# RMS norms by ScalarE's square root and VectorE's reciprocal in a two-block transformer kernel

## The chip, the core and the metric

The kernel runs on one core of a Trainium2 chip. The core has a matrix engine (TensorE; PE for its matmuls and PEld for its weight loads in the rows), VectorE (DVE), ScalarE (ACT), GpSimd (POOL) and SyncE (SP). Each works through its own list of instructions in order, and they meet only through semaphores. The metric is the time of one execution in microseconds, as the median of repeated runs of the same program.

## The reference, cut to what matters

The program computes two blocks one after the other on 512 tokens of width 1024. The first has two layers, each a mixer (convolution and a recurrence over 64-token chunks) and a feed-forward part, and takes 256 context tokens along. The second has attention and a mixture of 32 experts. What the change touches is the RMS norm ahead of each part:

```
def rmsnorm(x, g):
    xf = x.astype(jnp.float32)
    y = xf * lax.rsqrt(jnp.mean(xf * xf, axis=-1, keepdims=True) + RMS_EPS)
    return (y * g).astype(x.dtype)

def modulate(h, shift, scale):
    return h * (1.0 + scale) + shift

# first block, per layer
ux = modulate(rmsnorm(x, norm1_g[l]), sh1, sc1) @ w_in[l]
uc = modulate(rmsnorm(ctx, norm1_g[l]), csh1, csc1) @ w_in[l]
...
x = x + gt2 * swiglu(modulate(rmsnorm(x, norm2_g[l]), sh2, sc2), ffn_wg[l], ffn_wu[l], ffn_wd[l])
...
return rmsnorm(x, final_g)
# second block
h = modulate_2(rms_norm(x, g_attn[l]), sh1, sc1)
hc = modulate_2(rms_norm(ctx, g_attn[l]), csh1, csc1)
...
x = x + gt2 * moe_ffn(modulate_2(rms_norm(x, g_ffn[l]), sh2, sc2), ...)
return rms_norm(x, g_final)
```

## The kernel before, in words

The activations lie in SBUF as `xt`, features on the 128 partitions, in 8 tiles (k = 0 to 7) of 783 columns: 256 context tokens, a gap of 15, and 512 tokens of x. `parts(with_ctx)` gives the pieces that an elementwise step is cut into: 512 columns of x and, where the context takes part, another instruction for its 256 columns. Nothing plans the order of the work: each engine's program is written out by hand, and the semaphore waits in it set what runs when.

One norm goes like this, across four engines:

1. ScalarE squares the 8 tiles (`squares`, L2171), VectorE adds them up (`add_square`, L1414).
2. TensorE multiplies the sum by a 128x128 matrix of 1/1024 (`mean_square`, L796 to L807), so that each partition of a PSUM bank holds the mean square of each token. It raises `product_ready_act`.
3. ScalarE's `norm` (L2174) waits for that, takes the logarithm of mean + eps from PSUM into `rs` (L2182), raises and waits for `product_read_act`, and takes exp(-0.5 times it) in place (L2186). It raises `std_ready`.
4. VectorE's `norm` (L1417) waits for `std_ready` (L1420) and multiplies each tile of x by the gain and by `rs` into `ht` (L1426; L1423 for the last norm of the first block, which writes `xt`).
5. ScalarE adds the shift tile by tile (L2191), and TensorE's next product starts, or VectorE splits the tiles into parts for it (L1805 to L1819).

ScalarE's functions need their table in place. The compiler puts an ACT_TABLE_LOAD ahead of an instruction whose function the present table lacks. If two semaphores are waited for ahead of it, the first wait may end up on the load itself.

The `norm` pair is used seven times. The first block has four norms with a layer (first and second norm of layers 0 and 1) and a final one, the second block has two. The names used below, in order of time: A (layer 0, first), C (layer 0, second), D (layer 1, first), E (layer 1, second), F (the first block's final one), G (second block, before attention), H (second block, before the experts). A, C, D and G have the context along, E, F and H have not. A, D and G also wait for `modulated`, the gain and shift of their layer. An eighth norm, at the end of the program (L2598 to L2601), has its own code and isn't changed.

Other instructions that share the places: before D VectorE clears two buffers (`clear_pads`, L1433 and L1434) and only then comes to its norm. Between F and G ScalarE computes two exponentials of the attention's lambda (L2583), the first thing after the second block's inputs are in. After H, in `routing`, ScalarE copies the transposed tokens from PSUM (L2510, with a tiny copy of a one-column tile `junk` as a signal, L2512) and then takes the exponential of the top-4 logits (L2514), for which VectorE waits at L1998.

```
2182  ins = fn(f(rs), halves(j)[b], ACT.Ln, bias=EPS)
2186  ins = fn(f(rs), f(rs), ACT.Exp, scale=-0.5)
1420  dve.wait_ge(std_ready, w.next(std_ready))
1434  dve.memset(tmp, 0.0).then_inc(zeroed, 1)
2514  fn(expv, expv, ACT.Exp).then_inc(top_exp, 1)
2583  fn(lam[:, 2:4], lam[:, 0:2], ACT.Exp).then_inc(lam_exp, 1)
```

Of the kernel before, what the change touches and what calls it, by code (L numbers as in the profile page):

```python
# [9 lines left out]
ACT = mybir.ActivationFunctionType  # L10
# [29 lines left out]
EPS, LN_EPS, GN_EPS = 1e-6, 1e-5, 64e-5  # L40
# [172 lines left out]
def build(nc, ins, out):  # L213

    ctx = ExitStack()
    with ctx:
        def sb(name, cols, parts=P):
            return ctx.enter_context(nc.sbuf_tensor(name, [parts, cols], F32))[:, :]
# [7 lines left out]
        def sem(name):  # L226
            return ctx.enter_context(nc.semaphore(name))
# [10 lines left out]
        rs = sb("rs", W)  # L238
        mark, junk = sb("mark", 1), sb("junk", 1)
# [91 lines left out]
        def V(name, i=0, n=None):  # L331
            o, c = VOFF[name]
            return vec[:, o + i:o + i + (n or 1)]
# [20 lines left out]
        dve_chain = sem("dve_chain")  # L354
# [7 lines left out]
        std_ready = sem("std_ready")  # L362
# [127 lines left out]
        def xs(t):  # L490
            return t[..., XO:XO + SEQ]
# [7 lines left out]
        def parts(with_ctx):  # L499

            return ((xs, 0), (cs, 1)) if with_ctx else ((xs, 0),)
# [8 lines left out]
        def halves(j):  # L510

            return psum[:, 2 * j, :], psum[:, 2 * j + 1, 0:CTX]
# [866 lines left out]
        def _(dve):  # L1379
            w = Counts()  # L1380
# [36 lines left out]
            def norm(which, layer, with_ctx, final=None):  # L1417

                banks.pair("act")
                dve.wait_ge(std_ready, w.next(std_ready))  # L1420
                for k in range(KT):
                    if final:
                        stt(xs(xt[:, k, :]), xs(xt[:, k, :]), V(final, k), xs(rs), ALU.mult, ALU.mult).then_inc(x_tile, 1)  # L1423
                        continue
                    for f, b in parts(with_ctx):
                        ins = stt(f(ht[:, k, :]), f(xt[:, k, :]), gain[layer % 2][:, which, k, b:b + 1], f(rs), ALU.mult, ALU.mult)  # L1426
                    ins.then_inc(normed, 1)
                if final:
                    dve.wait_ge(x_tile, w.next(x_tile, KT))
# [420 lines left out]
            for layer in range(2):  # L1850
                updated()
                if layer == 1:
                    spread_conditions((0, 1), cond_wide)
                else:
                    for _ in range(2 * 5):
                        banks.pair("act")
                clear_pads()
                if layer == 0:
                    for k in range(1, KT):
                        add_square(k, "ht", True)  # L1860
                    modulation(0, 0, 2)
                norm(0, layer, True)
                w.skip(h_ready, KT)
                input_projection(layer)
                modulation(layer, 2, 6)
                modulation(layer + 1, 0, 2)
                dve.wait_ge(spilled, 16 * (layer + 1))
                dve.memset(R_s, 0.0).then_inc(state, 1)
                dve.wait_ge(state, w.next(state))
                recurrence(layer)  # L1870
                group_norm(4, layer == 0)
                mix_out(layer)
                dve.wait_ge(restored, 16 * (layer + 1))
                add_gated(2, layer, layer == 0, True, "mix")
                updated()
                norm(1, layer, layer == 0)
                feed_forward(layer)
                add_gated(5, layer, layer == 0, False, "ht")
            updated()
            norm(0, 1, False, "final1")  # L1880

            def lambdas():
# [246 lines left out]
            for k in range(KT):  # L2129
                dve.wait_ge(fin_sum, k + 1)  # L2130
                x = xs(xt[:, k, :])
                ins = stt(x, psum[:, k, :], mod[0][:, 5, k, 0:1], x, ALU.mult, ALU.add)
# [12 lines left out]
        def _(act):  # L2145
            w = Counts()
            banks = Results()
            fn = act.activation
# [13 lines left out]
            def squares(place, with_ctx, by_tile=True):  # L2162

                total, *temps = sums_of[place]
                f = whole(with_ctx)
                for k in range(KT):
                    if by_tile:
                        act.wait_ge(x_tile, w.next(x_tile))
                    if k >= 3:
                        act.wait_ge(sq_added, w.next(sq_added))  # L2170
                    fn(f(temps[k % 2] if k else total), f(xt[:, k, :]), ACT.Square).then_inc(sq_act, 1)  # L2171
                w.skip(sq_added, 2)

            def norm(shift, layer, with_ctx, place=None, final=False, modulations=0):  # L2174
                if place:
                    squares(place, with_ctx)
                if modulations:
                    act.wait_ge(modulated, w.next(modulated, modulations))
                j = banks.pair("act")
                act.wait_ge(ready["act"], banks.n["act"])  # L2180
                for f, b in parts(with_ctx):
                    ins = fn(f(rs), halves(j)[b], ACT.Ln, bias=EPS)  # L2182
                ins.then_inc(freed["act"], 1)
                act.wait_ge(freed["act"], banks.n["act"])
                for f, b in parts(with_ctx):
                    ins = fn(f(rs), f(rs), ACT.Exp, scale=-0.5)  # L2186
                ins.then_inc(std_ready, 1)
                for k in range(0 if final else KT):
                    act.wait_ge(normed, w.next(normed))
                    for f, b in parts(with_ctx):  # L2190
                        ins = fn(f(ht[:, k, :]), f(ht[:, k, :]), ACT.Identity, bias=mod[layer % 2][:, shift, k, b:b + 1])  # L2191
                    ins.then_inc(h_ready, 1)
# [199 lines left out]
            for layer in range(2):  # L2392
                norm(0, layer, True, "ht" if layer else None, modulations=1 + layer)
                act.wait_ge(zeroed, w.next(zeroed))
                input_projection(layer)
                recurrence(layer)
                group_norm(4, layer == 0, GN_EPS)
                for t in range(4):
                    act.wait_ge(grp_normed, w.next(grp_normed))
                    for f, b in parts(layer == 0):  # L2400
                        ins = fn(f(ht[:, 4 + t, :]), f(ht[:, 4 + t, :]), ACT.Identity, bias=V(f"gn_b{layer}", t), scale=V(f"gn_g{layer}", t))
                    ins.then_inc(y_scaled, 1)
                for _ in range(8 + 8):
                    banks.pair("dve")
                norm(3, layer, layer == 0, "mix")
                feed_forward(layer == 0)
                for _ in range(8):
                    banks.pair("dve")
            else:
                norm(0, 1, False, "ht", final=True)  # L2410
# [376 lines left out]
```

## Time and profile before

| | us |
|---|---|
| median of 3 runs | 4742.95 |
| lowest and highest | 4741.29, 4746.66 |
| the profiled execution, its own time | 4749.44 |
| its span in the trace | 4747.3 |
| PE busy (matmuls) | 4387.7 (92%) |
| DVE busy | 2246.1 (47%) |
| ACT busy | 1318.8 (28%) |
| mean granted clock of TensorE, as a share of full speed | 0.956 |

The profiled execution is 6.5 us above the median of the plain runs. The busy shares are averages over the whole program. At a norm TensorE stands still, and what counts there is the chain that runs through the other engines.

### The profile page before, as it was taken

What the parts mean: (1) busy time and instruction counts of PE and PEld (TensorE: products, weight loads), DVE (VectorE), ACT (ScalarE), POOL (GpSimd) and SP (SyncE); (2) the same over time, 40 slices, a digit from 0 to 9 for tenths busy, and PEclk for the clock granted to TensorE, in tenths of its full rate; (3) what the DMA queues carried; (4) which work ended last, traced back from release to release, by engine and by line L of the source; (5) the groups of instructions that cost most, each with busy time, mean ns of one, the idle gap of its engine ahead of it and who ended that gap; (6) DMA issues with size and microseconds to landing.
All of it is one profiled execution on the core that took longest, in us unless ns stands there. A gap on an engine that the chain in (4) does not pass through costs nothing.

```text
span 4747.3 us, 81444 instructions
## 1 busy us (share of the span) xinstructions
PE 4387.7 (92%) x35633; PEld 3064.4 (65%) x35633; DVE 2246.1 (47%) x3006; ACT 1318.8 (28%) x1666; POOL 113.6 (2%) x107
## 2 busy tenths in 40 slices
PE   6997998899999998899799969898699999999996
PEld 3557996588855555899388445444466666666664
DVE  2766775322200365776343020354366666666663
ACT  2023222100000113322200021253344444444441
POOL 0000000000000000000000000000200000000000
PEclk9998999899999998999899989898699999999998
DMA  5320000111111332000222224100389999999994
GB/s 227 140 108 28 4 4 31 52 63 63 63 42 47 146 120 107 3 4 4 81 89 93 76 87 161 43 1 18 132 322 348 351 351 347 351 346 347 350 347 163
DMA packets 115465, 671.65 MB, mean 141 GB/s; under 512 B 11472, under 2 KB 12496, under 8 KB 57072
## 3 DMA queue, kind: packets, MB, share of 16 engines
q1 hardware_dynamic: 102496, 610.68, 33.9%
q0 software_dynamic: 12672, 56.48, 4.2%
q8 instruction: 251, 4.11, 0.4%
q14 instruction: 46, 0.38, 0.0%
HBM read 637.62 MB, written 30.68 MB: 141 GB/s over the span
## 4 chain that ended last, share of the span: by engine, by line
PE 85%; DVE 8%; ACT 3%; DMA 2%; issue 1%; POOL 0%; SPq 0%; DVEq 0%; ACTq 0%; POOLq 0%
PE psum L731 58%; PE psum L1298 15%; PE psum L1313 9%; DMA ring<-stream 1%; DVE xt L1649 1%; PE psum L1291 1%; DVE work L1948 1%; PE psum L1272 1%; PE psum L1282 1%; PE psum L1186 1%; DVE work L1456 0%; DVE ht L1426 0%; POOL places L669 0%; DVE ht L1414 0%; DMA sum_rows<-work 0%
## 5 line engine op out<-in xcount | busy, mean ns | idle before, releaser
L731 PE MATMUL psum<-ht,ring 128*128 128x512 f32 (+3 forms) x2368 | 823.3, 508 | 23.0 <-ACT ht L2191 14.1
L731 PE MATMUL psum<-work 64*64 64x64 f32 (+3 forms) x12552 | 682.3, 240 | 50.4 <-ACT work L2298 18.8
L731 PEld LDWEIGHTS psum<-ht,ring 128*128 128x128 f32 (+2 forms) x2368 | 436.9, 186 | 407.6 <-issue 369.6
L731 PEld LDWEIGHTS psum<-work 64*64 64x64 f32 (+2 forms) x12552 | 527.4, 139 | 155.6 <-issue 86.1
L731 PE MATMUL psum<-work,ring 128*128 128x512 f32 (+2 forms) x1488 | 458.0, 469 | 15.8 <-DMA ring<-stream 8.6
L731 PE MATMUL psum<-work_parts,ahead_parts 128*128 128x512 f32 (+1 forms) x1056 | 378.9, 359 | 31.1 <-DVE ht_parts L1819 31.1
L731 PEld LDWEIGHTS psum<-work,ring 128*128 128x128 f32 (+1 forms) x1488 | 258.7, 197 | 213.0 <-issue 199.6
L731 PE MATMUL psum<-work_parts,ring_parts 128*128 128x512 f32 (+1 forms) x1056 | 379.1, 359 | 0.0
L731 PE MATMUL psum<-ht_parts,ahead_parts 128*128 128x512 f32 (+1 forms) x1056 | 377.1, 357 | 0.0
L1778 DVE SCALAR_TENSOR_TENSOR xt<-psum,mod,xt 128x512 f32<-128x512 f32 x40 | 32.8, 820 | 533.7 <-PE psum L731 533.7
L1298 PE MATMUL psum<-work_parts 128*128 128x512 f32 x1024 | 278.6, 393 | 0.0
L731 PEld LDWEIGHTS psum<-work_parts,ahead_parts 128*128 128x128 f32 x1056 | 199.6, 189 | 63.9 <-issue 31.4
L1313 PE MATMUL psum<-ring,work 128*128 128x512 f32 x512 | 225.1, 592 | 1.3 <-ACT work L2540 1.3
L1313 PE MATMUL psum<-ht,work 128*128 128x512 f32 x512 | 225.0, 592 | 0.0
L2051 DVE TENSOR_TENSOR ring_parts<-ring,work_parts 128x2048 fp32r<-128x2048 f32 x96 | 219.7, 2288 | 4.5 <-ACT work_parts L2530 3.4
L1298 PEld LDWEIGHTS psum<-work_parts 128*128 128x128 f32 x1024 | 192.8, 188 | 44.8
L731 PEld LDWEIGHTS psum<-ht_parts,ahead_parts 128*128 128x128 f32 x1056 | 200.2, 190 | 32.7
L731 PEld LDWEIGHTS psum<-work_parts,ring_parts 128*128 128x128 f32 x1056 | 200.2, 190 | 31.3
L1298 PE MATMUL psum<-ring_parts,work_parts 128*128 128x512 f32 x768 | 211.2, 397 | 0.0
L731 PE MATMUL psum<-work,xt 64*64 64x64 f32 x4608 | 183.2, 222 | 28.3 <-DVEq L1669 20.8
L1298 PE MATMUL psum<-ht_parts,work_parts 128*128 128x512 f32 x768 | 198.7, 393 | 0.0
L2530 ACT ACTIVATE work_parts<-ring 128x2048 fp32r<-128x2048 f32 x96 | 184.1, 1918 | 47.4 <-DMA ring<-w_in 32.0
(287 smaller groups left out, 5385.7 us busy)
## 6 DMA issues: line engine op xcount, KB each, us to landing
ring<-stream SPq DMA_DIRECT2D x192, 1024.0 KB, 4.9
ring<-w_in SPq DMA_DIRECT2D x192, 1024.0 KB, 6.8
ht<-w_in SPq DMA_DIRECT2D x64, 1024.0 KB, 4.8
ht<-w_out SPq DMA_DIRECT2D x64, 1024.0 KB, 7.5
ring<-w_out SPq DMA_DIRECT2D x64, 1024.0 KB, 7.0
xt_rows<-xt POOLq DMA_DIRECT2D x2, 3132.0 KB, 13.0
xt<-xt_rows POOLq DMA_DIRECT2D x2, 3132.0 KB, 10.8
xt<-x_cm SPq DMA_DIRECT2D x8, 256.0 KB, 10.1
```

The source lines that it names most:

```text
L731: mm = pe.matmul(*args, **kwargs)
L1186: mm = pe.transpose(psum[:, 2 * j + b, c:c + P], prob[:, GROUP_PROB[n], P * t:P * t + P], ident)
L1272: mm = flush(pe.transpose(psum[:, 4 + k // 4, P * (k % 4):P * (k % 4) + P], x_tok[:, P * k:P * k + P], ident))
L1282: mm = flush(pe.transpose(psum[:, 4 + k // 4, P * (k % 4):P * (k % 4) + P], act[:, P * k:P * k + P], ident))
L1291: flush(pe.matmul(psum[:, b, :], one_hot, b_parts[:, 512 * b:512 * b + 512], start=True, stop=False))
L1298: mm = flush(pe.matmul(psum[:, b, :], x[:, k, :], wt[:, 512 * b:512 * b + 512], start=False, stop=(k == KT - 1 and x is x_low)))
L1313: mm = flush(pe.matmul(psum[:, 6 + c, :], act_high[:, P * (2 * h + f):P * (2 * h + f) + P], wt[:, f, 512 * c:512 * c + 512], start=(h == 0 ...
L1649: ins = tt(dst[i % 2][:, g], ps, tri[:, g].to_broadcast([P, 4, 2, C]), ALU.mult)
L1778: ins = stt(x, px, mod[layer % 2][:, gate, k, 0:1], x, ALU.mult, ALU.add)
L1948: dve.tensor_reduce(nm, psum[:, 2 * j:2 * j + 2, :].rearrange("p b c -> p (b c)")[:, 0:KEYS], AX_X, ALU.max).then_inc(dve_chain, 1)
L2051: tt(low_slots[k], raw_slots[k], highs[j % HIGHS].bitcast(F32), ALU.subtract).then_inc(low_ready, 1)
L2530: fn(highs[j % HIGHS], raw_slots[n % EXPERT_RING], ACT.Copy).then_inc(high_ready, 1)
```

## The change

In ScalarE's norm the logarithm becomes a square root, with the same bias and the same operands. The exponential goes. Ahead of the wait for TensorE's product stands a new square root of the one-column tile `junk`, so that a load of the square root's table has an instruction to stand in front of. After the wait for the own result a one-column copy raises `std_ready`. In VectorE's norm a reciprocal of `rs` in place is added, one instruction for each part, with a wait for its end ahead of the products.

```
--- before.py
+++ after.py
@@ -1418,6 +1418,10 @@
 
                 banks.pair("act")
                 dve.wait_ge(std_ready, w.next(std_ready))
+                for f, b in parts(with_ctx):
+                    ins = dve.reciprocal(f(rs), f(rs))
+                ins.then_inc(dve_chain, 1)
+                dve.wait_ge(dve_chain, w.next(dve_chain))
                 for k in range(KT):
                     if final:
                         stt(xs(xt[:, k, :]), xs(xt[:, k, :]), V(final, k), xs(rs), ALU.mult, ALU.mult).then_inc(x_tile, 1)
@@ -2176,15 +2180,14 @@
                     squares(place, with_ctx)
                 if modulations:
                     act.wait_ge(modulated, w.next(modulated, modulations))
+                fn(junk, junk, ACT.Sqrt)
                 j = banks.pair("act")
                 act.wait_ge(ready["act"], banks.n["act"])
                 for f, b in parts(with_ctx):
-                    ins = fn(f(rs), halves(j)[b], ACT.Ln, bias=EPS)
+                    ins = fn(f(rs), halves(j)[b], ACT.Sqrt, bias=EPS)
                 ins.then_inc(freed["act"], 1)
                 act.wait_ge(freed["act"], banks.n["act"])
-                for f, b in parts(with_ctx):
-                    ins = fn(f(rs), f(rs), ACT.Exp, scale=-0.5)
-                ins.then_inc(std_ready, 1)
+                fn(junk, junk, ACT.Copy).then_inc(std_ready, 1)
                 for k in range(0 if final else KT):
                     act.wait_ge(normed, w.next(normed))
                     for f, b in parts(with_ctx):
```

The lines below L1420 move by 4 (VectorE's) and those below ScalarE's norm by 3. Three places show what moves in the engines' lists. Names in brackets are the semaphores that an instruction waits for.

ScalarE at norm D, from the last squares to the first shift, before and then changed:

```order
L2171 ACTIVATE ht<-xt 128x783 [waits squares_added,x_tile] x5
L2182 ACT_TABLE_LOAD [waits product_ready_act]
L2182 ACTIVATE rs<-psum 128x512 [waits modulated]
L2182 ACTIVATE rs<-psum 128x256
L2186 ACT_TABLE_LOAD
L2186 ACTIVATE rs<-rs 128x512 [waits product_read_act]
L2186 ACTIVATE rs<-rs 128x256
```

```order
L2175 ACTIVATE ht<-xt 128x783 [waits squares_added,x_tile] x5
L2183 ACT_TABLE_LOAD
L2183 ACTIVATE junk<-junk 128x1 [waits modulated]
L2187 ACTIVATE rs<-psum 128x512 [waits product_ready_act]
L2187 ACTIVATE rs<-psum 128x256
L2190 ACTIVATE junk<-junk 128x1 [waits product_read_act]
```

The first table load no longer waits for TensorE's product, and the second one is gone. A and G read like this; at C, E, F and H the first load stood without a wait before too.

VectorE at norm D, where the two buffers are cleared ahead of it, before and then changed:

```order
L1433 MEMSET work 128x3252 [waits cond_spread]
L1434 MEMSET work 128x1570
L1426 SCALAR_TENSOR_TENSOR ht<-xt,gain,rs 128x512 [waits std_ready,zeroed]
L1426 SCALAR_TENSOR_TENSOR ht<-xt,gain,rs 128x256
```

```order
L1437 MEMSET work 128x3252 [waits cond_spread]
L1438 MEMSET work 128x1570
L1422 RECIPROCAL rs<-rs 128x512 [waits std_ready,zeroed]
L1422 RECIPROCAL rs<-rs 128x256
L1430 SCALAR_TENSOR_TENSOR ht<-xt,gain,rs 128x512 [waits dve_chain]
L1430 SCALAR_TENSOR_TENSOR ht<-xt,gain,rs 128x256
```

Two reciprocals stand between the clearing and the first product of the norm, and the product waits for them.

ScalarE behind two of the norms. First the lambda's exponential between F and G, before and then changed; after that the one of the top-4 logits in the routing behind H, before and then changed:

```order
L2186 ACTIVATE rs<-rs 128x512 [waits product_read_act]
L2583 ACTIVATE lam<-lam 128x2 [waits lam_ready,ctx2_in]
L2171 ACTIVATE ht<-xt 128x783 [waits x_tile] x3
```

```order
L2190 ACTIVATE junk<-junk 128x1 [waits product_read_act]
L2586 ACT_TABLE_LOAD [waits lam_ready]
L2586 ACTIVATE lam<-lam 128x2 [waits ctx2_in]
L2175 ACTIVATE ht<-xt 128x783 [waits x_tile] x3
```

```order
L2510 ACTIVATE work<-psum 128x1024 [waits product_ready_act]
L2512 ACTIVATE junk<-junk 128x1 [waits product_read_act]
L2514 ACTIVATE work<-work 128x16 [waits top_ready]
```

```order
L2513 ACTIVATE work<-psum 128x1024 [waits product_ready_act]
L2515 ACTIVATE junk<-junk 128x1 [waits product_read_act]
L2517 ACT_TABLE_LOAD
L2517 ACTIVATE work<-work 128x16 [waits top_ready]
```

Both exponentials found their table in place before, since the norm ahead of them ended with one. Now each has a load of its own. Elsewhere the loads stand as before.

## Rows read from the trace of the kernel before

**Rows 1.** The page: the chain of work that ended last, shares of the span by engine.

```profile
PE 85%; DVE 8%; ACT 3%; DMA 2%; issue 1%; POOL 0%; SPq 0%; DVEq 0%; ACTq 0%; POOLq 0%
```

**Rows 2.** Timeline at norm A: start us, us, engine, line, what, count, idle before.

```profile
55.18 2.91 PE L731 MATMUL psum<-ht,con 128*128 128x256 f32 x6
...
58.17 1.28 ACT L2182 ACT_TABLE_LOAD   x1 [2.63 <-PE psum L731]
59.47 0.87 ACT L2182 ACTIVATE rs<-psum 128x512 f32<-128x512 f32 x2
60.36 1.28 ACT L2186 ACT_TABLE_LOAD   x1
61.65 0.94 ACT L2186 ACTIVATE rs<-rs 128x512 f32<-128x512 f32 x2
62.71 3.93 DVE L1426 SCALAR_TENSOR_TENSOR ht<-xt,gain,rs 128x512 f32<-128x512 f32 x7 [6.66 <-ACT rs L2186]
```

**Rows 3.** Timeline at norm C.

```profile
913.26 1.28 ACT L2182 ACT_TABLE_LOAD   x1
...
914.48 2.38 PE L731 MATMUL psum<-work,con 128*128 128x256 f32 x6 [3.44 <-DVE work L1414]
...
920.12 4.33 DVE L1426 SCALAR_TENSOR_TENSOR ht<-xt,gain,rs 128x512 f32<-128x512 f32 x8 [5.58 <-ACT rs L2186]
```

**Rows 4.** Timeline at norm D.

```profile
1553.11 2.71 PE L731 MATMUL psum<-ht,con 128*128 128x256 f32 x6 [3.44 <-DVE ht L1414]
...
1554.87 2.77 DVE L1433 MEMSET work<- 128x3252 f32 x1 [0.74 <-DVE work L1404]
...
1557.92 1.37 DVE L1434 MEMSET work<- 128x1570 f32 x1 [0.28 <-issue]
...
1560.43 8.17 DVE L1426 SCALAR_TENSOR_TENSOR ht<-xt,gain,rs 128x512 f32<-128x512 f32 x15 [1.15 <-ACT rs L2186]
```

**Rows 5.** Timeline at norm E.

```profile
2356.93 1.14 PE L731 MATMUL psum<-work,con 128*128 128x256 f32 x4 [2.81 <-DVE work L1414]
...
2358.10 0.60 ACT L2182 ACTIVATE rs<-psum 128x512 f32<-128x512 f32 x1 [0.77 <-PE psum L731]
...
2360.75 5.39 DVE L1426 SCALAR_TENSOR_TENSOR ht<-xt,gain,rs 128x512 f32<-128x512 f32 x8 [3.75 <-ACT rs L2186]
```

**Rows 6.** Groups of instructions on DVE by form: busy us, mean ns | idle before.

```profile
L1926 DVE RECIPROCAL work<-work 128x1 f32<-128x1 f32 x32 | 5.3, 164 | 1.1
L1926 DVE RECIPROCAL work<-work 128x2 f32<-128x2 f32 x16 | 2.7, 166 | 0.6
L2001 DVE RECIPROCAL work<-work 128x4 f32<-128x4 f32 x1 | 0.2, 179 | 0.0
L1951 DVE TENSOR_SCALAR work<-work 128x1 f32<-128x1 f32 x64 | 9.8, 154 | 2.2
L1414 DVE TENSOR_TENSOR ht<-ht 128x512 f32<-128x512 f32 x7 | 4.9, 693 | 0.9
```

**Rows 7.** Timeline from the lambda's exponential to the product of norm G.

```profile
2793.93 0.20 ACT L2583 ACTIVATE lam<-lam 128x2 f32<-128x2 f32 x1 [14.70 <-DVE lam L1888]
2794.04 2.33 ACT L2171 ACTIVATE ht<-xt 128x783 f32<-128x783 f32 x3
...
2795.73 7.06 DVE L1414 TENSOR_TENSOR ht<-ht 128x783 f32<-128x783 f32 x7 [0.54 <-ACT ht L2171]
...
2802.85 2.93 PE L731 MATMUL psum<-ht,con 128*128 128x256 f32 x6 [26.19 <-DVE ht L1414]
...
2810.37 8.16 DVE L1426 SCALAR_TENSOR_TENSOR ht<-xt,gain,rs 128x512 f32<-128x512 f32 x15 [7.58 <-ACT rs L2186]
```

**Rows 8.** Timeline in the routing behind norm H.

```profile
3375.06 0.20 ACT L2512 ACTIVATE junk<-junk 128x1 f32<-128x1 f32 x1
...
3375.17 0.20 ACT L2514 ACTIVATE work<-work 128x16 f32<-128x16 f32 x1
3375.47 0.17 DVE L1999 TENSOR_REDUCE work<-work 128x4 f32<-128x16 f32 x1 [2.09 <-ACT work L2514]
```

More of the change, by code:

```diff
@@ L1420, in norm @@
                 dve.wait_ge(std_ready, w.next(std_ready))
+                for f, b in parts(with_ctx):
+                    ins = dve.reciprocal(f(rs), f(rs))
+                ins.then_inc(dve_chain, 1)
+                dve.wait_ge(dve_chain, w.next(dve_chain))
                 for k in range(KT):
@@ L2178, in norm @@
                     act.wait_ge(modulated, w.next(modulated, modulations))
+                fn(junk, junk, ACT.Sqrt)
                 j = banks.pair("act")
@@ L2181, in norm @@
                 for f, b in parts(with_ctx):
-                    ins = fn(f(rs), halves(j)[b], ACT.Ln, bias=EPS)
+                    ins = fn(f(rs), halves(j)[b], ACT.Sqrt, bias=EPS)
                 ins.then_inc(freed["act"], 1)
                 act.wait_ge(freed["act"], banks.n["act"])
-                for f, b in parts(with_ctx):
-                    ins = fn(f(rs), f(rs), ACT.Exp, scale=-0.5)
-                ins.then_inc(std_ready, 1)
+                fn(junk, junk, ACT.Copy).then_inc(std_ready, 1)
                 for k in range(0 if final else KT):
```

## The prediction

> **What bounds the kernel now.** The first view to read is the page's chain of work that ended last: PE holds 85% of it, DVE 8%, ACT 3% [rows 1]. So TensorE sets the time, except where it stands still and waits for a chain through other engines. The norms are such places. The second view is the timeline around each of the seven. Look there for three moments: the end of TensorE's mean square, the two table loads of 1.28 us with their ACTIVATEs, and the first product on DVE. At A TensorE ends at 58.09, and DVE starts at 62.71 [rows 2]: 4.62 us, and nothing else runs on ScalarE or DVE that they would have to wait for. C takes 3.26 us (916.86 to 920.12), for there the first load ran at 913.26, beside the additions and the matmuls [rows 3]. D takes 4.61 (1555.82 to 1560.43) [rows 4], E 2.68 (2358.07 to 2360.75) [rows 5], G 4.59 (2805.78 to 2810.37) [rows 7]. F and H have E's shape and take 2.69 each. All seven are serial with TensorE's work behind them, so what this stretch loses or gains goes to the end of the program.
>
> Three views then price the pieces: the timeline for loads and ACTIVATEs, the groups by form for DVE's reciprocal, and the order of the two programs for the waits.
>
> **What goes.** The logarithm becomes a square root of the same operands, which I cost at the same 0.87 us for both parts, 0.60 for one. The exponential goes with its load: 1.28 + 0.94 us and two gaps of 0.02 with the context [rows 2]. At A, D and G the first load also waited for TensorE. Now nothing holds it, and it runs right after the last square, or at A after the last copy of the modulation. Load and junk square root take 1.5 us; the cover is the mean-square matmuls alone, 2.91 us at A, 2.71 at D and 2.93 at G [rows 2, 4, 7], and at D and G the last addition ahead of them. C shows that this works: its load ended at 914.54 against a product ready at 916.86 [rows 3]. Without that cover it would cost 1.28 again.
>
> **What comes on ScalarE.** The junk copy waits for the square root's end and costs 0.20, the price of the same kind of copy [rows 8]. From ScalarE's last instruction to DVE's first I count 0.10 us, as before (61.65 + 0.94 to 62.71) [rows 2]. The chain up to DVE's start is then 0.02 + 0.87 + 0.02 + 0.20 + 0.10 = 1.21 us with the context, 0.94 without.
>
> **What comes on DVE: the term that decides.** The trace has reciprocals of 1, 2 and 4 columns only: 164, 166 and 179 ns, beside 154 ns for a plain one-column operation [rows 6]. An ordinary operation goes from 154 ns at one column to 693 at 512, 1.05 ns per column. From 2 to 4 columns the reciprocal adds 13 ns, 6.5 per column, and 179 - 154 over four columns is 6.25. The groups of 1 and 2 columns are means of 32 and 16 instructions that differ by 3 ns at most, so the step to 179, though from one instruction, is too large for an ordinary rate. Only the step from 1 to 2, 2 ns, reads near it, and a fixed minimum at the small end would explain that. The bounds by these rows: 2 ns per column below, and 10 above (what the first column adds to 154). I take 6.25, which fits 2 and 4 columns. It gives 0.154 + 512 x 0.00625 = 3.35 us for x, 1.75 for the context, 5.04 for the pair, which I let overlap by 0.07 (DVE's operations overlap a little: eight products at C take 4.33 us [rows 3]). The wait for `dve_chain` adds 0.04 in each. Nothing covers this: ScalarE waits for `normed`, and TensorE for ScalarE.
>
> A rule of the Trainium skill can be set beside that. "VectorE: DVE Perf Modes", in the section on the fixed hardware budget, says that a reciprocal runs as an iterated divide with a repeat count of 8; at the 0.96 GHz of its specifications that would be, as an estimate, 8.3 ns per column, and the sum below would come to about +27 us instead. The rows on 2 and 4 columns lie under it, but on the same side of an ordinary rate.
>
> **The sum.** With the context: 1.21 + 5.04 + 0.04 = 6.29 us against 4.62 at A, 3.26 at C and 4.59 at G: +1.67, +3.03, +1.70. Without: 0.94 + 3.35 + 0.04 = 4.33 against 2.68, 2.69, 2.69: +4.93 for the three. D is another matter. There DVE clears two buffers until 1559.29, and only then comes to the norm; before, that ended 1.15 us ahead of ScalarE's result [rows 4]. ScalarE will now be done at about 1557.05, 2.2 us before DVE can take it. So DVE starts at 1559.34 and its first product at 1564.42, against 1560.43: +3.99. The seven norms make +15.3 us.
>
> Two loads are added where the norm used to leave the exponential's table. The lambda's exponential ran at 2793.93, and the squares behind it came right after; DVE's additions waited 0.54 us for them and then kept their pace to the product of G [rows 7]. The new load waits for `lam_ready` too, so nothing hides its 1.28 us. In the routing the exponential ran at 3375.17, right behind the last copies, and DVE had been idle for 2.09 us waiting for it [rows 8]. The load comes between: +1.28. What hangs on DVE there is the chain to the experts' places, which the whole expert part waits for. Together +2.56.
>
> Total +17.9 us. Made against the profiled execution that is 4749.4 to 4767.3. The plain runs lie 6.5 us lower, and I carry the difference over to their median: 4742.95 + 17.9 = 4760.9.
>
> **The rivals.**
>
> *An ordinary rate (the other side).* If the reciprocal streams at 1.05 ns per column, its pair costs 1.04 us and the single one 0.69. Place: DVE between `std_ready` and the first product. A and G then gain 2.3 each, C 1.0, E, F and H 1.0 each, and D nothing, since the clearing ends too late. That is -8.6, and +2.56 for the two loads: -6.1, 4736.9, not slower. It decides below about 2.2 ns per column, where the sum is zero; it needs the 4-column row to be an odd one, and the 1 to 2 step speaks for it.
>
> *A dearer reciprocal.* At 10 ns per column the pair costs 7.9 and the single one 5.3: norms +32.7, in all +35, 4778. The first column's 10 ns above a plain operation speaks for it, the 2-column row (166, where it would be 174) against. The page's count of 8 lies between this and my forecast.
>
> *The change doesn't do what it says.* If the square root's load still ran behind the product, it would cost 1.28 in up to seven norms, +9 on top of the forecast: 4770. Against it: in the changed order the load stands ahead of every wait, and at C such a load ran early.
>
> *The loss is given back.* Prefetch or a later wait could absorb some of it, as at the router, where later steps wait for copies by ScalarE too. If half were absorbed: 4752. Against it: all seven norms and both exponentials have an idle TensorE behind them, and the chain runs through the norms.
>
> **How the numbers follow.** The forecast, 5.2 to 6.7 ns per column, has 0.68; the sum moves by 4.6 us for each ns, so it spans 4756 to 4763. The dearer reciprocal has 0.13, of which the part up to 8.3 ns lies below 4771. The ordinary rate has 0.11, the late load 0.03, the loss given back 0.05. A range from 4753 to 4771 leaves out the ordinary rate and the upper end of the dearer one. A measurement of this kernel can tell 0.2% (9.5 us) from no change, so slower means above 4752.4. The forecast, the dearer one, the late load and part of the last make 0.83; the ordinary rate lies within 0.2% for the most part, 0.14 with the rest. Faster by over 0.2% would need a reciprocal that is quicker than an ordinary operation, or an ordinary rate with both new loads hidden: 0.03.
>
> **What would show it.** The rows of RECIPROCAL 128x512 and 128x256 first: near 3350 and 1750 ns. Then the loads ahead of the junk square root, all ended before TensorE's mean square does, at A, D and G too. From that product's end to DVE's first product: about 6.3 us at A, C and G, 4.3 at E, F and H, and at D some 8.6, with DVE coming straight from the clearing. A load of 1.28 ahead of each of the two exponentials, and DVE's idle time in the routing up from 2.09 to about 3.4. The prediction is wrong if the wide reciprocal costs under 3 ns per column, or if the time between the norms changes by more than a microsecond or two.

## The result: 20 us slower, and the profile after

The changed kernel takes 4762.46 us (median of 6 runs, 4756.89 to 4765.94), the kernel before 4742.12 in the same comparison (4740.60 to 4746.66). The ratio is 1.0041, 95% interval 1.0028 to 1.0054. The prediction was 4761, range 4753 to 4771. A second comparison of five rounds, below under `changed_again`, gave 4761.25 against 4745.63, 1.0032 (1.0020 to 1.0045).

The profiled execution of the changed kernel took 4760.78 us, its span is 4758.6. The chain of work that ended last has one new entry, the reciprocal at L1422; PE keeps its 85% and DVE goes from 8% [rows 1] to 9%:

```profile
PE 85%; DVE 9%; ACT 3%; DMA 2%; issue 1%; POOL 0%; SPq 0%; DVEq 0%; ACTq 0%; POOLq 0%
PE psum L731 58%; PE psum L1298 15%; PE psum L1313 9%; DVE xt L1653 1%; DMA ring<-stream 1%; PE psum L1291 1%; DVE rs L1422 1%; PE psum L1186 1%; PE psum L1272 1%; PE psum L1282 1%; DVE work L1952 0%; DVE work L1460 0%; DVE ht L1430 0%; POOL places L669 0%; DVE ht L1414 0%
```

The groups of instructions by form on DVE price it (busy us, mean ns | idle before):

```profile
L1422 DVE RECIPROCAL rs<-rs 128x512 f32<-128x512 f32 x7 | 23.5, 3353 | 17.2 <-ACT junk L2190 17.2
L1422 DVE RECIPROCAL rs<-rs 128x256 f32<-128x256 f32 x4 | 6.8, 1694 | 0.0
```

Together that is 30.3 us of DVE; for the single instructions 3.35 and 1.75 us were forecast. Next the timelines of three norms. First norm C in the changed kernel, which answers to [rows 3]; ScalarE's rows and then DVE's:

```profile
914.09 1.28 ACT L2183 ACT_TABLE_LOAD   x1
915.38 0.20 ACT L2183 ACTIVATE junk<-junk 128x1 f32<-128x1 f32 x1
917.73 0.87 ACT L2187 ACTIVATE rs<-psum 128x512 f32<-128x512 f32 x2 [2.15 <-PE psum L731]
918.63 0.20 ACT L2190 ACTIVATE junk<-junk 128x1 f32<-128x1 f32 x1
```

```profile
918.95 4.96 DVE L1422 RECIPROCAL rs<-rs 128x512 f32<-128x512 f32 x2 [3.57 <-ACT junk L2190]
923.95 8.17 DVE L1430 SCALAR_TENSOR_TENSOR ht<-xt,gain,rs 128x512 f32<-128x512 f32 x15
```

The load and the junk square root end at 915.58, 2.1 us before the product is there. ScalarE's part is short, and then DVE works 4.96 us on the reciprocals. Norm D answers to [rows 4], with the clearing ahead of the reciprocal:

```profile
1558.18 2.93 PE L731 MATMUL psum<-ht,con 128*128 128x256 f32 x6 [3.44 <-DVE ht L1414]
```

```profile
1562.05 0.20 ACT L2190 ACTIVATE junk<-junk 128x1 f32<-128x1 f32 x1
```

```profile
1559.93 2.77 DVE L1437 MEMSET work<- 128x3252 f32 x1 [0.74 <-DVE work L1404]
1562.98 1.37 DVE L1438 MEMSET work<- 128x1570 f32 x1 [0.28 <-issue]
1564.38 4.96 DVE L1422 RECIPROCAL rs<-rs 128x512 f32<-128x512 f32 x2
1569.38 8.56 DVE L1430 SCALAR_TENSOR_TENSOR ht<-xt,gain,rs 128x512 f32<-128x512 f32 x16
```

ScalarE is done at 1562.25, and DVE takes up the reciprocal at 1564.38 without a recorded wait, straight from the clearing. The square root and the reciprocal at norm E (answers to [rows 5]):

```profile
2365.77 0.60 ACT L2187 ACTIVATE rs<-psum 128x512 f32<-128x512 f32 x1 [0.56 <-PE psum L731]
2366.40 0.20 ACT L2190 ACTIVATE junk<-junk 128x1 f32<-128x1 f32 x1
```

```profile
2366.71 3.35 DVE L1422 RECIPROCAL rs<-rs 128x512 f32<-128x512 f32 x1 [2.04 <-ACT junk L2190]
2370.10 5.39 DVE L1430 SCALAR_TENSOR_TENSOR ht<-xt,gain,rs 128x512 f32<-128x512 f32 x8
```

The stretch from the end of TensorE's mean square to DVE's first product, read the same way in each trace (us):

| norm | before | forecast | changed | change |
|---|---|---|---|---|
| A | 4.62 | 6.29 | 6.24 | +1.62 |
| C | 3.26 | 6.29 | 6.25 | +2.99 |
| D | 4.61 | 8.60 | 8.27 | +3.66 |
| E | 2.68 | 4.33 | 4.37 | +1.69 |
| F | 2.69 | 4.33 | 4.36 | +1.67 |
| G | 4.59 | 6.29 | 6.24 | +1.65 |
| H | 2.69 | 4.33 | 4.37 | +1.68 |
| sum | 25.14 | 40.46 | 40.10 | +14.96 |

The two added loads, at the lambda (answers to [rows 7]) and in the routing (answers to [rows 8]):

```profile
2804.61 1.28 ACT L2586 ACT_TABLE_LOAD   x1 [18.77 <-DVE lam L1892]
2805.90 0.20 ACT L2586 ACTIVATE lam<-lam 128x2 f32<-128x2 f32 x1
```

```profile
3386.62 0.20 ACT L2515 ACTIVATE junk<-junk 128x1 f32<-128x1 f32 x1
3386.84 1.28 ACT L2517 ACT_TABLE_LOAD   x1
3388.13 0.22 ACT L2517 ACTIVATE work<-work 128x16 f32<-128x16 f32 x1
```

```profile
3388.45 0.17 DVE L2003 TENSOR_REDUCE work<-work 128x4 f32<-128x16 f32 x1 [3.04 <-ACT work L2517]
```

From the start of the last signal copy to DVE's sum it was 0.41 us (3375.06 to 3375.47) [rows 8] and is 1.83, so this load costs 1.42. It reaches TensorE: its idle time ahead of the routing's next product (the one that waits for DVE's L2016, now L2020) went from 2.29 to 3.54 us. DVE's wait for the lambda went from 0.41 to 1.69 us, 1.28. All local readings together: 14.96 + 1.28 + 1.42 = +17.7 us.

The two profiled spans differ by 11.3 us only (4747.3 and 4758.6). The other 6.4 us lie in the stretches outside the norms, where apart from the two added loads nothing in the code changed. From DVE's first product of G to the end of TensorE's mean square at H it took 537.52 us before and 534.27 changed. That is the largest difference, and over two microseconds, which the prediction had named as a sign of being wrong. But this stretch took 534.27, 535.93, 533.89, 534.77 and 534.00 us in five traces of the changed kernel and its variants with the same code there, and 537.52 and 536.31 in two of the kernel before, so single executions differ by two microseconds in it without any change, and what is left of the 3.25 isn't explained by these runs. Within one comparison whole executions of the same kernel differ by up to 8 us (before) and 13 us (changed). The medians do the counting: +20.3 in one comparison, +15.6 in the other, with 17.7 between them and inside both intervals.

### The profile page after: what moved, and what is told of

Read it like the earlier page. It is cut to its first block, busy times and chain, and to the rows that moved or that the text cites. A ratio compares the mean times of both kernels' runs of the same rounds, so it can differ in the third digit from the quotient of the medians.

```text
span 4758.6 us, 81450 instructions
## 1 busy us (share of the span) xinstructions
PE 4382.8 (92%) x35633; PEld 3060.3 (64%) x35633; DVE 2274.3 (48%) x3017; ACT 1309.6 (28%) x1664; POOL 113.2 (2%) x107
## 4 chain that ended last, share of the span: by engine, by line
PE 85%; DVE 9%; ACT 3%; DMA 2%; issue 1%; POOL 0%; SPq 0%; DVEq 0%; ACTq 0%; POOLq 0%
PE psum L731 58%; PE psum L1298 15%; PE psum L1313 9%; DVE xt L1653 1%; DMA ring<-stream 1%; PE psum L1291 1%; DVE rs L1422 1%; PE psum L1186 1%; PE psum L1272 1%; PE psum L1282 1%; DVE work L1952 0%; DVE work L1460 0%; DVE ht L1430 0%; POOL places L669 0%; DVE ht L1414 0%
```

## The experiments

My theory is the prediction's: a reciprocal costs 6.25 ns per column, nothing covers it, and with D's clearing and two added loads it is the whole change. Rivals: the loss lies in handovers or shifted work rather than in the reciprocal, part of it is given back later, or the price per column isn't what two narrow rows promised. Comparisons are against runs of the kernel before on the same chip: 4741.97 us for the first four, 4744.67 for the next four, 4745.63 for the last two.

### The reciprocal taken away

ScalarE takes 1/sqrt of the absolute value in one step, so DVE has nothing to do between `std_ready` and its products.

```
+                fn(warm, junk, ACT.Abs_reciprocal_sqrt, bias=EPS)
-                fn(junk, junk, ACT.Sqrt)
-                    ins = fn(f(rs), halves(j)[b], ACT.Sqrt, bias=EPS)
+                    ins = fn(f(rs), halves(j)[b], ACT.Abs_reciprocal_sqrt, bias=EPS)
...
-                for f, b in parts(with_ctx):
-                    ins = dve.reciprocal(f(rs), f(rs))
-                ins.then_inc(dve_chain, 1)
-                dve.wait_ge(dve_chain, w.next(dve_chain))
```

> The changed kernel without its reciprocals. ScalarE takes 1/sqrt in one step, with another table that is brought in at the same place, so DVE's reciprocals and the wait behind them go and nothing else moves (the results are close to the right ones, not equal, so the same work follows). Theory (the wide reciprocal is the whole loss): from the end of TensorE's mean square to DVE's first product 1.25 us at A, C and G, 0.95 at E, F and H, and at D about 3.5, straight from the clearing; against the kernel before -3.4, -2.0, -3.4, -1.8 (three times) and -1.1, and +2.6 for the two added loads: about -12.5 us, 4730, that is 30 us below the changed kernel. Rival (the loss lies in the handovers, the loads or a shift of the work behind the norms): the kernel stays within a few us of the changed one, or at least above the kernel before.

Measured: 4733.72 us, ratio 0.998 (0.997 to 0.999), 8.3 us under the kernel before. From product to first product it takes 1.26 us at A, 1.25 at C and G, 0.97 to 0.98 at E, F and H, and 3.54 at D. DVE's first product of norm G:

```profile
2800.67 8.56 DVE L1426 SCALAR_TENSOR_TENSOR ht<-xt,gain,rs 128x512 f32<-128x512 f32 x16 [4.23 <-ACT junk L2186]
```

TensorE's product was ready at 2799.42. This is 28.7 us under the changed kernel by the medians of the two comparisons (30 expected). Handovers and loads are as in the changed kernel, the one-step function takes the square root's 0.87 and 0.60 us, and all of the loss has gone with the reciprocals. The rival that puts it elsewhere falls. It also shows that the rest of the change was a gain: the seven stretches at the norms are 14.9 us shorter than before, and the two added loads take 2.7 of that back. The local sum is thus -12.2, against -8.3 by the medians; the interval (-4.7 to -14.2) holds both.

### The reciprocal done three times

```
+                for _ in range(3):
+                    for f, b in parts(with_ctx):
+                        ins = dve.reciprocal(f(rs), f(rs))
+                    ins.then_inc(dve_chain, 1)
+                    dve.wait_ge(dve_chain, w.next(dve_chain))
```

> The changed kernel with each reciprocal done three times in a row (the value is the same again), a wait behind each. Theory (nothing covers DVE here, and what a norm loses reaches the end): +10.0 us in each of A, C, D and G and +6.8 in each of E, F and H, +60.3 us over the changed kernel, 4823. Rival (part of the loss is given back later by prefetch or by slack in other engines): clearly less than 60, 30 if half is given back.

Measured: 4819.76 us, ratio 1.0159 (1.0143 to 1.0176), 57.3 us over the changed kernel. Locally A, C and G take 16.24 to 16.25 us, D 18.29, E, F and H 11.13 to 11.14: +60.3 in all. What a norm loses reaches the end nearly whole, within the spread of the medians, so the rival that half is given back falls. The exposure was read from one chain, and this is the test of it at a size that the total time can show.

### The price by width

Ten reciprocals of ones on `rs`, one after the other, at the start of the program, where DVE waits for the inputs.

```
+            for n in (1, 2, 4, 8, 16, 32, 64, 128, 256, 512):
+                dve.reciprocal(rs[:, 0:n], rs[:, 0:n]).then_inc(dve_chain, 1)
+                dve.wait_ge(dve_chain, w.next(dve_chain))
```

> The changed kernel with ten more reciprocals of ones, 1 to 512 columns wide, where DVE waits for the inputs at the start anyway. Theory of the prediction (154 ns and 6.25 per column): 254 ns at 16 columns, 354 at 32, 554 at 64, 954 at 128, 1754 at 256, 3354 at 512. Rival (a floor at the small end and a steeper line behind it, as the changed kernel's 3353 and 1694 ns would have it: 35 ns and 6.48 per column): 166 ns up to 16 columns or more, 242 at 32, 450 at 64, 864 at 128. No change of the total time beyond the noise.

The groups by form of its profile (columns as above):

```profile
L1854 DVE RECIPROCAL rs<-rs 128x512 f32<-128x512 f32 x1 | 3.4, 3353 | 0.0
L1854 DVE RECIPROCAL rs<-rs 128x256 f32<-128x256 f32 x1 | 1.8, 1753 | 0.0
L1854 DVE RECIPROCAL rs<-rs 128x128 f32<-128x128 f32 x1 | 1.0, 953 | 0.0
L1854 DVE RECIPROCAL rs<-rs 128x64 f32<-128x64 f32 x1 | 0.6, 554 | 0.0
L1854 DVE RECIPROCAL rs<-rs 128x16 f32<-128x16 f32 x1 | 0.3, 253 | 0.0
L1854 DVE RECIPROCAL rs<-rs 128x4 f32<-128x4 f32 x1 | 0.2, 178 | 0.0
L1854 DVE RECIPROCAL rs<-rs 128x2 f32<-128x2 f32 x1 | 0.2, 166 | 0.0
L1854 DVE RECIPROCAL rs<-rs 128x1 f32<-128x1 f32 x1 | 0.2, 164 | 0.0
```

From 4 to 512 columns the price is 153 ns + 6.25 ns per column (4: 178, 64: 553, 512: 3353). One column lies above that line, 164 ns where it gives 159; 2 columns, at 166, are on it within a nanosecond. The rival of a floor with 6.48 per column falls. The 1694 ns of the 256 columns in the norm is the same instruction behind another one: the pair takes 4.96 us where 3.35 + 1.75 would be 5.10, an overlap of 0.14, not 0.07. The run took 4760.72 us, no change.

### The exponential's tables early

```
                 norm(0, 1, False, "ht", final=True)
+                fn(warm, V("q_norm"), ACT.Exp)
...
             def routing():
+                fn(warm, V("q_norm"), ACT.Exp)
```

> The changed kernel with a one-column exponential ahead of the lambda's (behind norm F) and ahead of the routing's copies (behind norm H), so that the exponential's table is loaded while ScalarE waits. Theory (both added loads were exposed): the lambda's exponential follows its sums at once, DVE's idle time for it falls from 1.7 to 0.4 us, and DVE's idle time in the routing from about 3.0 to about 1.7; each place gives back 1.28 us, 2.6 in all, which the total time may not show. Rival (the routing's load was hidden behind the copies' waits): no change in the routing.

ScalarE and DVE in the routing of this kernel:

```profile
3372.00 1.28 ACT L2509 ACT_TABLE_LOAD   x1
...
3389.79 0.20 ACT L2517 ACTIVATE junk<-junk 128x1 f32<-128x1 f32 x1
3389.91 0.20 ACT L2519 ACTIVATE work<-work 128x16 f32<-128x16 f32 x1
```

```profile
3390.20 0.17 DVE L2003 TENSOR_REDUCE work<-work 128x4 f32<-128x16 f32 x1 [1.58 <-ACT work L2519]
```

The load runs where ScalarE waits 11 us for TensorE, and from signal copy to sum it is 0.41 us again; TensorE's idle time behind it is 2.09 us instead of 3.54. At the lambda DVE's wait is 0.4 us instead of 1.7. Both loads were exposed, and the rival of a hidden one in the routing falls. The time of its one run, 4763.67, can't show 2.7 us; that these reach the end of the program is argued from TensorE's idle time, not shown by the total.

### The clearing moved behind norm D

```
-                clear_pads()
                 if layer == 0:
+                    clear_pads()
...
                 norm(0, layer, True)
+                if layer == 1:
+                    clear_pads()
```

> The changed kernel with the clearing of the two buffers in layer 1 moved behind norm D's products on DVE. Theory (at D the reciprocal waited for the clearing, not for ScalarE): from the end of TensorE's mean square to DVE's first product 6.25 us instead of 8.27, like A, C and G, and the clearing (4.4 us) then lies beside TensorE's first product, where nobody waits for it: -2.0 us at D. Rival (ScalarE waits for the clearing before its first gate, so that the gain is given back there): the first gate of layer 1 comes no earlier against norm D than in the changed kernel.

From product to first product D takes 6.25 us, like A, C and G: ScalarE's result now sets the start, and the 2.02 us that the clearing held back are gone. DVE at D:

```profile
1564.54 4.97 DVE L1422 RECIPROCAL rs<-rs 128x512 f32<-128x512 f32 x2 [3.16 <-ACT junk L2192]
1569.54 8.57 DVE L1430 SCALAR_TENSOR_TENSOR ht<-xt,gain,rs 128x512 f32<-128x512 f32 x16
1578.73 2.77 DVE L1437 MEMSET work<- 128x3252 f32 x1 [0.62 <-issue]
```

That part of the theory holds. Not all of it arrived, though. The load ahead of the first gate (L2202, here L2204) starts 22.76 us after the mean square in the changed kernel (1561.11 to 1583.87) and 21.69 here (1563.29 to 1584.98), so 1.07 of the 2.02 are left. ScalarE didn't wait for the clearing but for TensorE's product, so the rival falls. The stretches around TensorE's restart show why, first of the changed kernel and then of this one (busy time and count by engine, then the granted clock):

```profile
1573.80:1575.80 2.00, 2.00 (x7) 1.31 (x6) 2.00 (x5) 2.00 (x5) 0.00 (x0) 0.78 0.00 0
1575.80:1577.80 2.00, 2.00 (x8) 1.20 (x7) 2.00 (x5) 2.00 (x5) 0.00 (x0) 1.00 0.00 0
```

```profile
1574.00:1576.00 2.00, 2.00 (x5) 1.17 (x4) 2.00 (x5) 2.00 (x4) 0.00 (x0) 0.50 0.00 0
1576.00:1578.00 2.00, 2.00 (x6) 1.04 (x5) 2.00 (x4) 2.00 (x5) 0.00 (x0) 0.81 0.00 0
```

TensorE started its product at 1571.83 and 1571.99, and the clock was back at 2.4 GHz some 2 us later in the second: 7 and 8 matmuls in two microseconds against 5 and 6. Two microseconds more at half the clock are one microsecond of work, which is what is missing.

TensorE stood still for 10.72 us in the first and 8.70 in the second, but a shorter gap isn't needed for a later return. The traces of `exp_tables_early`, `changed_again` and `reciprocal_widths` have the changed kernel's code at D and a gap of 10.72 to 10.73 us. In two of them and in the changed kernel's own the full clock came 2.8 to 2.9 us after the restart, in `exp_tables_early` 6.0 us after it, later than the 4.8 us here. Its restart was at 1575.20:

```profile
1577.20:1579.20 2.00, 2.00 (x5) 1.18 (x4) 2.00 (x5) 2.00 (x4) 0.00 (x0) 0.50 0.00 0
1579.20:1581.20 2.00, 2.00 (x4) 1.01 (x3) 2.00 (x4) 2.00 (x5) 0.00 (x0) 0.50 0.00 0
```

There the load ahead of the first gate came 24.35 us after the mean square, against 22.76 in the changed kernel, with nothing changed at D: 3.2 us more at half the clock, 1.6 us lost. So the clock's return moves this stage by up to 1.6 us from one execution to the next, and the 1.07 says nothing against the 2.02.

### The early table alone

One part of the change on the kernel before: the junk operation ahead of the wait, as a logarithm.

```
                     act.wait_ge(modulated, w.next(modulated, modulations))
+                fn(warm, junk, ACT.Ln, bias=EPS)
                 j = banks.pair("act")
```

> The kernel before with one part of the change alone: a one-column logarithm ahead of the wait for TensorE's product, so that the logarithm's table can come in early; the exponential stays. Theory: at A and G the load no longer stands behind the product, 4.6 to 3.35 us from product to DVE's first one; at D only the 1.15 us that DVE had left behind its clearing are gained; nothing at C, E, F and H, where the load ran early before. In all -3.7 us. Rival (the load was covered anyway): no change at A and G.

A 3.27 us, C 3.26, D 3.28, G 3.26; E, F and H unchanged at 2.68 to 2.70. So A and G gain 1.35 and 1.33 as expected, and D gains 1.33, a little over the 1.15 forecast, since TensorE's mean square ended 0.2 us later relative to the clearing here. In all -4.0 us. The one run took 4741.84 against 4744.67. The early load is worth what was said, and it needs neither the square root nor the reciprocal.

### One table for logarithm and exponential

```
+            def log_exp_table():
+                if table[0] != 6:
+                    act.add_instruction(mybir.InstLoadActFuncSet(
+                        name=nc.get_next_instruction_name(), engine=mybir.EngineType.Activation, act_func_set_id=6, ins=[], outs=[]))
+                table[0] = 6
...
+                table[0] = None
+                log_exp_table()
                 if modulations:
                     act.wait_ge(modulated, w.next(modulated, modulations))
```

> The kernel before with the table that holds both the logarithm and the exponential loaded ahead of each of the seven norms' waits, and no other load in them; the functions stay. Theory (the exposed loads were the price of the old norm, and the reciprocal isn't needed to get rid of them): from product to first product 1.95 us at A, C and G, 1.4 at E, F and H, about 3.5 at D: -2.7, -1.3, -2.7, three times -1.3 and -1.1, no added loads behind F and H: -11.7 us, 4730. Rival: the loads move elsewhere (other functions need their table again) and less than half of it is left.

Measured: 4728.91 us, ratio 0.9966 (0.9954 to 0.9978). From product to first product A takes 2.05 us, C 1.98, E, F and H 1.40, G 2.04, D 3.28. Against the kernel before that is -11.6 by the local readings; the medians say -15.8. The functions cost the same as before, only the loads are gone from the path.

Then the same for the other pairs of logarithm and exponential (key norms, group norms, the convolution's norm, the attention's norms, the final norm), 28 table loads in the trace instead of 56:

> As one_table_norms, and the same table also for the key norms, the group norms, the convolution's norm, the query and key norms of the attention, the attention's last norm and the final norm: about 28 table loads instead of 55. Theory: besides the -11.7 us of the norms one load less (1.28) in each pair whose exponential stands on the path to TensorE; before, DVE waited for the exponential in two key norms, in two group norms, twice in the attention's norms and in the last norm: -8 to -15 more, 4715 to 4722. Rival (those loads lie beside other work): no more than the norms' -11.7 and the final norm's -1.3.

Measured: 4722.54 us, ratio 0.9955 (0.9942 to 0.9969), 22.1 us under the kernel before. Norm D there:

```profile
1543.83 1.28 ACT L2154 ACT_TABLE_LOAD   x1
1548.07 0.87 ACT L2191 ACTIVATE rs<-psum 128x512 f32<-128x512 f32 x2 [2.96 <-PE psum L731]
1548.97 0.94 ACT L2195 ACTIVATE rs<-rs 128x512 f32<-128x512 f32 x2
1552.44 8.54 ACT L2200 ACTIVATE ht<-ht,mod 128x512 f32<-128x512 f32 x16 [2.53 <-DVE ht L1426]
```

Logarithm and exponential follow each other with a gap of 0.03 us. The step from the norms' version to this one is 6.4 us by the medians, less than the 8 to 15 that were expected, and the two intervals overlap. Against the trace of the norms' version DVE's waits go from 13.9 to 11.3 us at the group norms and from 6.6 to 4.1 at the key norms, and the final norm takes 1.33 us from product to first product instead of 2.61: 6.4 us together. At the attention's last norm nothing is gained: DVE waits 15.7 us for it, and 15.0 in the norms' version.

And with D's clearing moved as well:

> As one_table_everywhere (4722.5 us against 4744.7 in its rounds), with the clearing of the two buffers in layer 1 moved behind norm D's products, as in clearing_behind. Theory (at D the clearing is what DVE's first product waits for): product to first product 2.0 us instead of 3.3 at D, so -1.3 us there, less if TensorE's clock comes back later behind the shorter gap, as it did in clearing_behind, where 2.0 us gained at the norm were 1.1 at the first gate. The total time can't tell 1 us: 4721 to 4723 by the same rounds. Rival: ScalarE's first gate of layer 1 waits for the clearing, and the gain is zero or less at that gate.

Measured: 4721.67 us, ratio 0.9946 (0.9932 to 0.9960). D takes 2.05 us instead of 3.27, and the load of the first gate comes 17.86 us after the mean square (1547.42 to 1565.28) instead of 18.39 (1547.98 to 1566.37), so 0.5 of the 1.2 us arrives. Again the clock makes the difference: it was back 5.5 us after the restart here and 4.1 us in the trace of the version before. The total can't tell the two versions apart. Both beat both kernels of the case.

### The changed kernel once more

> The changed kernel once more, in five rounds beside the kernel before, to place its time better than the first six runs did (4756.89 to 4765.94). Theory: +17.9 us by the sum of the seven norms (+15.3) and the two loads (+2.6), 1.0038 of the kernel before. Rival (something that the local readings miss adds or gives back): outside 1.0030 to 1.0046.

Measured: 4761.25 us against 4745.63, ratio 1.0032 (1.0020 to 1.0045). The local readings repeat: 6.24, 6.25, 8.28, 4.36, 4.37, 6.24, 4.37. The ratio lies inside the bounds that were set, near the lower one, and its interval holds the sum's 1.0038. The interval is wider than the bounds, so a few us that the local readings miss can't be excluded.

## Why the prediction was right, point by point

- **What bounds the kernel.** The norms were read as serial with TensorE. `reciprocal_three_times` confirms it: 60.3 us more in the norms gave 57.3 at the end.
- **What goes, and the early load.** Right: the loads ran early at all seven norms, A, D and G too, and the square root took 0.87 and 0.60 us like the logarithm. `early_log_table` prices this part alone at 4.0 us.
- **The reciprocal's price.** The term that decided. It came from three rows of 1, 2 and 4 columns, and the wide instructions cost 3353 and 1753 ns where 3354 and 1754 were worked out. Part of that is luck, since a 4-column row of a single instruction carried the slope; but what separated it from an ordinary rate was 22 ns against a spread of 3, and that was no luck. The rule of the Trainium skill ("VectorE: DVE Perf Modes", section on the fixed hardware budget: an iterated divide with a repeat count of 8) put the price on the right side of an ordinary rate. As 8 cycles a column, 8.3 ns, it doesn't fit: the runs show 6.25, which is 6 cycles at that page's 0.96 GHz.
- **The sizes in the norms.** A, C and G within 0.05 us, E, F and H within 0.04. Two small misses cancel in part: the pair overlaps by 0.14, not 0.07, and ScalarE's part takes 1.25 us instead of 1.21 (0.98 instead of 0.94). Of that, 0.02 is the handover to DVE, taken as 0.10, while its own row of A gives 0.12 (61.65 + 0.94 to 62.71).
- **D and its clearing.** Right in kind: DVE came from the clearing with no wait, and `clearing_behind` took 2.02 us off. Mis-sized by 0.33: +3.66 instead of +3.99. TensorE's mean square took 2.93 us in the changed trace against 2.71 before, so more of the clearing lay beside it: that is 0.23 of the miss, and the pair's overlap most of the rest. The term took its start from the one execution of before.
- **The two loads.** 1.28 and 1.42 for 1.28 each. The 1.42 has 0.14 more: the exponential had overlapped the copy ahead of it by 0.09, and the rest is gaps and 0.02 of the exponential itself. `exp_tables_early` gives both back. The sign named for it, DVE idle for about 3.4 us, came out at 3.04, since the 2.09 before wasn't the exponential alone: in that trace the third copy had waited 0.43 us for TensorE, and in the changed one it hadn't.
- **The sum.** +17.9 forecast, +17.7 by the local readings, +20.3 and +15.6 by the medians. The predicted 4760.9 lies 1.6 us from the first median. That close an agreement is luck, for the two comparisons differ by 4.7.
- **The rivals.** The ordinary rate and the dearer reciprocal fall with the widths, the late load with the timelines, the loss given back with the threefold reciprocal. Two figures of the prediction's text are off without touching the forecast: with 4.6 us for each ns the sum is zero at 2.4 ns per column, not 2.2, and the three chances listed for slower make 0.84 before any part of the last is added, not 0.83 with it.

## What to carry to other kernels

An exchange of a short operation with a table load for an operation without one has to be priced at the width at which it runs: a reciprocal of 512 columns took 3.35 us here, more than the load and the exponential that it replaced (1.9). Narrow rows of the same instruction in the trace can give that price, if their fixed part is taken off by a plain one-column operation. Before an operation is replaced to save table loads, see whether the loads can run during a wait, and whether one table serves both functions: those two steps, done for the other pairs too, took 22 us off, where the replacement added 16 to 20. A small gain at a norm is best read at the norm itself, since the stage behind it moves by as much with TensorE's clock. And a function that leaves another table behind moves a load to whoever comes next, at this place twice onto the path.

## What the runs showed of the hardware that I had not expected

- The reciprocal's line is exact from 4 to 512 columns (153 ns + 6.25 per column) with ones as input, and the norms' real data gave the same 3353 ns.
- The full clock came back 2.8, 2.9, 2.9 and 6.0 us after TensorE's restart at D in four traces with the same code and the same idle gap (10.72 to 10.73 us), and 4.8 us after it behind a gap of 8.70. The length of the gap alone doesn't decide it. What does isn't settled by these runs. The spread is worth 1.6 us at the first gate.
- A one-step 1/sqrt on ScalarE cost 0.60 us for 512 columns, the same as the logarithm. From TensorE's product to DVE's first one it left 0.98 us without the context and 1.25 with it.
